# Holding back Pool's bias write in a projection until ten weight pieces are split

## What was changed

Before its bias write Pool now waits until the tenth piece has been split, beside the wait for the bias row itself. All else stays. The tenth piece is the second ring piece after the one of kind a.

```diff
             @block.gpsimd
             def _(pool):
                 pool.wait_ge(ready, 1)
+                pool.wait_ge(low, 10)
                 pool.dma_start(d["skew"], ext[:].unsqueeze(1).broadcast_to([8, P, EXT])).then_inc(skewed, 16)
                 pool.wait_ge(skewed, 16)
```

## What the kernel has to compute

```python
xn = rmsnorm(x, p['norm1_g'])
aq, ak, av, bq, bk, bv, blr, br, cq, gl = jnp.split(xn @ p['w_in'], IN_OFFSETS, axis=-1)
...
dist = qi + A_BLOCK - kj
bias = rel_bias_heads(rel_bias, dist)
...
s = jnp.einsum('bqkgd,bskd->bkgqs', qblk, kblk, preferred_element_type=jnp.float32) * scale + bias
```

## The kernel as it stood

| what | value |
|---|---|
| time, median of three runs | 4487.09 us (4485.05 to 4497.49) |
| profiled execution: time, span | 4482.91 us, 4481.1 us |
| PE busy, share of the span | 3942.0 us, 88% |
| DVE busy, share of the span | 2845.7 us, 64% |
| Pool issues the `skew` write at | 107.49 us |
| cast of a weight piece on ACT, subtraction on DVE | 1.04 us, 1.22 us |
| granted PE clock from 120 to 140, 140 to 160, 160 to 180 us | 0.74, 0.84, 0.84 |
| granted PE clock from 200 to 400 us | 1.00 |

### One profiled run, no edit

How to read it: one execution, slowest core, us unless ns; L and a number is a source line. 1 busy time by engine, 2 the same in 40 slices (tenths; PEclk the granted TensorE clock), 3 DMA queues, 4 the chain that set the end, 5 groups by cost and what they waited for, 6 DMA issues and landing times. The chain is left out here.

```text
span 4481.1 us, 58256 instructions
## 1 busy us (share of the span) xinstructions
PE 3942.0 (88%) x21975; PEld 3703.9 (83%) x21975; DVE 2845.7 (64%) x5001; ACT 1202.3 (27%) x1885; POOL 1124.7 (25%) x713
## 2 busy tenths in 40 slices
PE   4799884769999699999766599999999999999998
PEld 2798563558888599999655599999999999999998
DVE  3000345342222368787999788888788888888886
ACT  2112334121111222222588521222222222222221
POOL 1001000000000222222477400144434443334442
PEclk8899776589999799999999899999999999999999
DMA  2211100011112012222133566677777778777775
GB/s 100 66 33 36 49 33 19 21 40 43 43 43 75 30 61 75 76 77 82 75 166 152 208 188 183 182 249 242 252 237 248 252 248 252 239 250 249 247 254 180
DMA packets 364895, 622.16 MB, mean 139 GB/s; under 512 B 224721, under 2 KB 233601, under 8 KB 360747
## 3 DMA queue, kind: packets, MB, share of 16 engines
q1 hardware_dynamic: 283411, 331.80, 23.4%
q0 software_dynamic: 75072, 271.23, 18.7%
q10 hardware_dynamic: 6240, 16.99, 1.0%
HBM read 542.33 MB, written 78.12 MB: 138 GB/s over the span
## 5 line engine op out<-in xcount | busy, mean ns | idle before, releaser
L73 PE MATMUL ps<-x_act_high,x_v_high 128*128 128x400 f32 x2048 | 710.2, 347 | 43.5 <-DVE x_v_low L2079 25.9
L74 PE MATMUL ps<-x_act_low,x_v_high 128*128 128x400 f32 x2048 | 705.1, 344 | 0.0
L75 PE MATMUL ps<-x_act_high,x_v_low 128*128 128x400 f32 x2048 | 704.3, 344 | 0.0
L2105 DVE TENSOR_TENSOR xn<-xn,ps 128x400 f32<-128x400 f32 x1024 | 542.2, 562 | 50.5 <-PE ps L75 50.1
L2063 POOL DMA_INDIRECT x_rows<-in_u_rows,row_of x256 | 329.8, 1288 | 778.8 <-DVE x_row_hid L2122 724.7
L73 PE MATMUL ps<-hd_high,x_u_high 128*128 128x400 f32 x1408 | 484.9, 344 | 0.0
L74 PE MATMUL ps<-hd_low,x_u_high 128*128 128x400 f32 x1408 | 482.9, 343 | 0.0
L75 PE MATMUL ps<-hd_high,x_u_low 128*128 128x400 f32 x1408 | 481.9, 342 | 0.0
L2063 POOL DMA_INDIRECT x_rows<-in_v,row_of x256 | 334.1, 1305 | 471.4 <-DVE xn L2125 425.6
L73 PEld LDWEIGHTS ps<-x_act_high,x_v_high 128*128 128x128 f32 x2048 | 385.4, 188 | 58.3 <-DVE xn L2105 31.8
L74 PEld LDWEIGHTS ps<-x_act_low,x_v_high 128*128 128x128 f32 x2048 | 385.0, 188 | 0.0
(11 more groups left out here) (338 smaller groups left out, 7699.6 us busy)
## 6 DMA issues: line engine op xcount, KB each, us to landing
x_v_raw<-in_v SPq DMA_DIRECT2D x128, 512.0 KB, 5.2
gates<-gm_out SPq DMA_DIRECT2D x25, 2048.0 KB, 6.3
x_g<-gates SPq DMA_DIRECT2D x64, 800.0 KB, 9.2
x_u_raw<-in_u SPq DMA_DIRECT2D x88, 512.0 KB, 4.6
wq_raw<-in_u SPq DMA_DIRECT2D x40, 512.0 KB, 3.2
kept<-kept_act ACTq DMA_DIRECT2D x40, 400.0 KB, 2.4
x_act<-kept SPq DMA_DIRECT2D x40, 400.0 KB, 4.2
wg_raw<-in_w_m SPq DMA_DIRECT2D x24, 512.0 KB, 3.7
```

The source lines that it names most:

```text
L73: pe.matmul(out, w[0], x[0], start=first, stop=False)
L74: pe.matmul(out, w[0], x[1], start=False, stop=False)
L75: return pe.matmul(out, w[1], x[0], start=False, stop=last)
L2105: dve.tensor_tensor(dst, dst, m.ps[:, 4 + x % 4, 0:DC], ALU.add).then_inc(added, 1)
```

## Expected

It took TensorE in the projection to be paced by weight pieces passing through one raw buffer; 18.5 us gained at the start, less 1 to 2 us for the moved write, gave 4,470 us, range 4,463 to 4,478.

## Measured

The edit hardly moved the run time (-0.26%).

The kernel with the change takes 4475.9 us (median of 11 runs, 4469.33 to 4484.22) against 4488.16 us (median of 11 runs, 4482.63 to 4497.49) for the kernel before. The medians lie 12.3 us apart. The ratio is 0.9974, or 0.26% less, with a 95% interval from 0.9965 to 0.9983. It is faster, by a little less than 0.3%; the interval reaches to both sides of that line. The profiled execution took 4469.33 us, with a span of 4467.5 us.

A forecast was written before the change was run, and what follows sets the result against it.

The forecast's parts named there:

- The first term, the faster start: Start of the projection: without Pool's write the second piece is split at about 118.5 us, the eighth at 156.5, 18.5 less.
- The chain of steps: Early projection: after ScalarE copies the finished piece, pieces three to eight follow in 5.5 us steps, 126.7 to 156.5 us.
- The load issued at the same moment as the write: Projection, at the tenth split: the weight load issued together with Pool's moved write should land ahead of it.
- the cost where the write was moved to: Projection, after the tenth split: the next load may land 15 to 20 us late, mostly covered by TensorE's piece; 1 to 2 us.
- The other side: After the tenth split: two loads held 34 us each, TensorE stalls some 20 us, low clock; about 4,493 us; slower 0.03.

## Review

### Why the prediction was right in kind and missed a size

**The main cause.** Pool's write of the bias rows to HBM, 1,536 KB from eight partitions, takes 34 us at 48.7% of the time of 16 DMA engines, as much as eight that are never idle (measured where it ran with no load beside it). Placed among the first weight pieces it made the second piece's load last 21.5 us in place of 3.2, and TensorE waited 10.6 us for that piece alone. Held back, it let the first eight pieces go by 17.1 us sooner (44.9 us from the first split to the eighth against 62.0). Moving only the read-back and leaving the write early took 4489.9 us, ratio 1.0004 to the kernel before, so it was the write. Leaving it early but sourcing as many bytes from 128 partitions made it land in 6.9 us and the eighth split follow the first by 45.3 us, so it was how the write occupies the engines and not its bytes; that kernel's table is not the bias. Of the 17.1 us, 5.0 were given back where the write went, which leaves 12.1.

**The first term, the faster start.** Forecast: the second piece split at about 118.5 us, the eighth at 156.5, 18.5 us gained. Measured: 117.9 and 157.3 us (ends of the rows at 116.69 and 156.11), and 17.1 us gained when counted from the first split. The chain of steps held; its step was 5.8 us on average (127.29 to 156.11 us in five steps) and not 5.5, since the forecast took every load at the median of 3.2 us, and the five took 3.2 to 3.8.

**The load issued at the same moment as the write.** Forecast to land ahead of it. It did, in 3.4 us, and the next split came at its usual distance, 11.5 us after (238.06 and 249.55).

**The term that failed: the cost where the write was moved to.** Forecast: the next load lands 15 to 20 us late, which TensorE's piece in work nearly covers, 1 to 2 us in all. The lateness was right, 21.4 us against 3.2, or 18.2 us. The cover was mis-sized: TensorE's piece in work lasts 11.5 us, too short for that alone. Part of the lateness is hidden by a wait that the forecast left out. ScalarE casts a piece only once the piece two places earlier is done and copied out of PSUM, so even a prompt load waits: with the write released one piece earlier that load took 3.4 us, and its split still came 11.6 us after the one before (251.76 and 263.39). Here it came 23.7 us after (249.55 and 273.26), so 12.1 of the 18.2 us reached the split. The piece in work covered 8.9 of these: at the usual distance the split would have ended near 262.4 us, and TensorE ran out of work at 271.3. The remaining 3.2 us it waited, for the split that ended at 274.5. On top came the clock: granted 0.91 on average from 260 to 280 us, between the 1.2 and the 2.4 GHz level, after a stretch at 1.00 and the idle 3.2 us. That cost some 1.7 us by the count of matmuls; the forecast had a lower clock only in its way to a slower kernel, not in its own sum. The sum was 5.0 us. With the write released one piece earlier, into the long stretch that loads nothing, the time from the tenth split to the last was 151.02 us, the very figure of the kernel before, against 156.02: the collision and nothing else took the 5.0 us.

**The other side.** The forecast's way to a slower kernel, a stall of some 20 us from two held loads, with 4,493 us in all, did not come: one load was held, and TensorE stalled for 3.2 us.

**The sum.** Forecast 18.5 less 1 to 2, so about 17 us and 4,470 us. Measured 17.1 less 5.0, so 12.1 in the traces and 12.3 in the runs: 4475.9 us, ratio 0.9974 (0.9965 to 0.9983). The time lies in the range of 4,463 to 4,478. It is 5.9 us above the forecast: 1.4 of gain that did not come, 3.5 of cost over the middle of 1 to 2, and 1.1 by which the kernel before is slower over 11 runs than over the three that the forecast started from (4488.16 and 4487.09). That these add up so closely is partly luck, as the rest of the kernel differs by 9 us from trace to trace. The likeliest class, faster by over 0.3% with a chance of 0.74, did not come; the one given 0.23, within 0.3%, did, though the interval does not part the two.

**Why eight partitions make a slow write.** The traces show eight engines' worth of load for eight source partitions (0.487 x 16 = 7.8) and, for 128 partitions, 0.963 of 16 with the load beside it. The Trainium skill, page "DMA: Bandwidth & Descriptors", section "Why a DMA increments its semaphore by 16 and not by 1", says that a transfer runs on the largest number of engines up to 16 that divides the slowest dimension above one of both sides, which would be eight here; the trace agrees. The write from eight partitions moved 1,536 KB in 34.1 us, or 46 GB/s. The Trainium skill, page "SBUF — State Buffer", section "Door 1: The DMA port swizzle (why `[64,N]` ≈ `[32,N]`)", ties bandwidth to the ports that the partitions reach, at 27.2 GB/s each; by its rule for the partition number the first eight partitions reach two, so an estimate from that page is 54 GB/s. The measured 46 is near that, but no run here varied the ports alone, so how much is owed to the engines and how much to the ports stays open.

### What to carry to other kernels

Before a transfer that nobody waits for is placed, look at its share of the DMA engines and its length, not at its bytes: 48% for 34 us here meant that half of the next load's packets were held and it landed 18 us late. When such a transfer is moved, look for a stretch without loads as long as it is; one piece earlier saved the 5.0 us that the new place cost. The width of its source may make the move needless: as many bytes from 128 partitions were out of the way in 6.9 us. No run shows what it would cost to bring the bias rows to 128 partitions first.

### What the runs showed of the hardware that was not expected

- The held load took 21.5 us when issued some 6 us after the write and 21.4 us when issued some 11 us after it (113.0 and 250.8 us, the write at 107.5 and 240.0). It neither waited for the write's end nor shared evenly from the start: in the kernel before half its packets passed by 117 us, then none up to 127, then the rest by 135 while the write still ran, about packet for packet (from 127 to 133 us 8 to 11 of the load in each us, 8 to 12 of the write). What held it for the ten us in between is open.
- The write from eight partitions took 34.0 to 34.5 us in four traces, at three places, with a held load beside it and with none. It lost 0.4 us to the load at most (34.5 against 34.1); the load lost 18.
- The rest of the kernel, from the last split to the end, lay between 4073.4 and 4082.4 us over the five profiled executions. Times of whole runs could not tell the 5.0 us; the time from the tenth split to the last told it: 156.02 us with the collision, 151.01 or 151.02 in the four traces without.
